# Residuals of two projections: transposed by VectorE in 32x32 blocks instead of by TensorE

### What is the reference?

```python
h = jnp.concatenate([meta, x], axis=1)      # 16 + 256 tokens of 2048, float32
u = rmsnorm(h, attn_norm_w[l])
...                                          # recurrence and attention give m
h = h + m @ w_out[l]                         # out projection, residual h
u = rmsnorm(h, ffn_norm_w[l])
a = causal_dwconv(u @ w_ffn_gate[l], ffn_conv_w[l], ffn_conv_b[l])
h = h + (jax.nn.silu(a) * (u @ w_ffn_up[l])) @ w_ffn_down[l]   # down projection, residual h
return rmsnorm(h, final_norm_w)[:, N_META:]
```

### What does the change do?

The TensorE transposes of both residuals are gone. For the out projection GpSimd loads `x` in pieces of 32 channels (128 bytes) so that 32x32 blocks lie where a block transpose of VectorE puts them right (`x_sh`; `xm_sh` for the two meta tokens); VectorE turns them (`xt`, `xm`) and adds them as it takes the sum out of PSUM. For the down projection VectorE turns each finished `h_res` tile into `h_sh`, ScalarE's queue stores it in pieces of 128 bytes to `h_spill` in memory, and GpSimd loads it token by token over `h_res` as `h_tok`; VectorE adds the first half's banks to it. The loops of ScalarE and VectorE over the 16 out units are unrolled.

```diff
-        x_st = [at(f"x_st{a}", BIAS + 3072 * a, [P, 3, 256]) for a in range(2)]
+        x_sh = [at(f"x_sh{a}", (BIAS, R[4])[a], [P, 4, SEQ]) for a in range(2)]
+        xt = [at(f"xt{a}", BIAS + 4096 + 1024 * a, [P, SEQ]) for a in range(2)]
+        xm_sh = at("xm_sh", R[7] + 5184, [P, KT, 32])
+        xm = at("xm", R[4] + 4096, [P, KT, 32])
+        h_sh = [at(f"h_sh{a}", R[4] + 6144 + 1024 * a, [P, SEQ]) for a in range(4)]
...
+        x_blocks = x[0].rearrange("(b j) (k a i) -> a j k b i", j=32, a=4, i=32)
+        meta_blocks = meta_tokens.rearrange("j (k a i) -> a j k i", a=4, i=32)
+        h_blocks = h_spill.rearrange("(b j) (k a i) -> a j k b i", j=32, a=4, i=32)
...
-            def x_panel(slot, cols):
-                pool.dma_start(x_st[slot][:, 1:3, :], x_rows[:, :, cols]).then_inc(x_st_in[slot], 16)
-                pool.dma_start(x_st[slot][P - 2:P, 0, :], meta_tokens[T0:META, cols]).then_inc(x_st_in[slot], 16)
+            def x_quad(q):
+                for a in range(4):
+                    for k in range(4):
+                        pool.dma_start(x_sh[q % 2][32 * a:32 * a + 32, k, :].rearrange("j (b i) -> j b i", i=32),
+                                       x_blocks[a, :, 4 * q + k, :, :]).then_inc(x_sh_in[q % 2], 16)
...
-            for b in range(2):
-                steps.link(pool, pool.memset(x_st[b][:, 0, :], 0.0))
-                x_panel(b, slice(256 * b, 256 * b + 256))
-            with pool.Fori(0, 3) as i:
-                steps.enter(i, 8)
-                for b in range(2):
-                    pool.wait_ge(xt_turned, 4 * i + (2 * b + 2))
-                    x_panel(b, ds(512 * i + (512 + 256 * b), 256))
-                    for a in range(2):
-                        squares(4 * i + (2 * b + a), ds(4 * i + (2 * b + a), 1))
-            steps.leave(3)
-            for n in range(12, 16):
+            pool.wait_ge(projected, U_MERGE)
+            pool.wait_ge(ya_ready, 9)
+            pool.memset(xm_sh[:], 0.0).then_inc(xm_zeroed, 1)
+            x_quad(0)
+            pool.wait_ge(xm_zeroed, 1)
+            for a in range(4):
+                pool.dma_start(xm_sh[32 * a:32 * a + 2, :, :], meta_blocks[a, T0:META, :, :]).then_inc(xm_in, 16)
+            pool.wait_ge(projected, U_OUT)
+            x_quad(1)
+            for n in range(16):
+                if n in (4, 8):
+                    pool.wait_ge(xt_turned, n)
+                    x_quad(n // 4 + 1)
                 if n == 15:
                     pool.tensor_copy(spare[:, 5:6], ssq[:, 0:1]).then_inc(ssq_ready, 1)
                 squares(n, slice(n, n + 1), n == 15)
+            pool.wait_ge(u2h_ready, 16)
+            pool.wait_ge(u2l_ready, 16)
+            for a in range(4):
+                pool.wait_ge(h_out[a], 4 * 64)
+            pool.wait_ge(ssq_ready, 2)
+            for c in range(2):
+                pool.dma_start(h_tok[c][:], h_spill[:, 1024 * c:1024 * c + 1024].rearrange("(t p) n -> p t n", p=P))\
+                    .then_inc(h_in, 16)
...
-                    if u % 2 == 0:
-                        pe.wait_ge(x_st_in[u // 2], 32 * i + 32)
                     pe.wait_ge(out_free, 4 * i + (u + 1))
-                    bank = ps[6 + u % 2]
-                    for t in range(3):
-                        ins = mm(bank[:, P * t:P * t + P], x_st[u // 2][:, t, P * (u % 2):P * (u % 2) + P], ident[:],
-                                 is_transpose=True, start=(t == 0), stop=False, skip_group_check=True)
-                    ins.then_inc(xt_turned, 1)
                     pe.wait_ge(lo_ready, 4 * i + (n + 1))
                     for k in range(KT):
                         if u == 0 and k >= 14:
                             pe.wait_ge(m_ready, k + 1)
-                        acc = bank[:, P - 2:P - 2 + TQ]
-                        mm(acc, w_hi[n % 4][:, k, :], m_hi[:, k, :], start=False, stop=False, skip_group_check=True)
-                        mm(acc, w_hi[n % 4][:, k, :], m_lo[:, k, :], start=False, stop=False, skip_group_check=True)
-                        ins = mm(acc, w_lo[n % 4][:, k, :], m_hi[:, k, :], start=False, stop=(k == KT - 1),
-                                 skip_group_check=True)
+                        ins = products(ps[6 + u % 2][:, 0:TQ], n % 4, (k,), lambda k: m_hi[:, k, :],
+                                       lambda k: m_lo[:, k, :])
                     ins.then_inc(projected, 1)
...
-                def residual(c, u, t):
-
-                    for g in range(4):
-                        mm(ps[down_bank(0, c, u, t)][:, P * g:P * g + P],
-                           h_res[:, 8 * c + 2 * g + u, 2 + P * t:2 + P * t + P], ident[:], is_transpose=True,
-                           start=(g == 0), stop=False, skip_group_check=True)
-
                 def down(j, t, half=half, u_down=u_down):
 
                     s = (u_down + j) % 4
                     for i in range(4):
                         c, f = down_at(j, i)
-                        if f == 0 and half == 0:
-                            residual(c, j % 2, t)
                         acc = ps[down_bank(half, c, j % 2, t)][:]
                         rows = slice(P * t, P * t + P)
-                        mm(acc, hid_hi[:, f, rows], down_hi[s][:, i, :], start=(f == 0 and half == 1), stop=False,
+                        mm(acc, hid_hi[:, f, rows], down_hi[s][:, i, :], start=(f == 0), stop=False,
                            skip_group_check=True)
...
-            def out_unit(i, u, split):
-                act.wait_ge(out_free, 4 * i + (u + 3))
-                activation(u2_hi[:, ds(4 * i + u, 1), :].rearrange("p a t -> p (a t)"),
-                           h_res[:, ds(4 * i + u, 1), :].rearrange("p a t -> p (a t)"), ACT.Copy,
-                           scale=vec_a[:, ds(4 * i + (V_FFN + u), 1)]).then_inc(u2h_ready, 1)
-                split()
-
-            loop(U_OUT, 4, 4, out_unit, early=1)
+            for u in range(16):
+                act.wait_ge(out_free, u + 3)
+                activation(u2_hi[:, u, :], h_res[:, u, :], ACT.Copy, scale=vec_a[:, V_FFN + u:V_FFN + u + 1])\
+                    .then_inc(u2h_ready, 1)
+                ahead(U_OUT + u + 1)
+                act.wait_ge(h_turned, u + 1)
+                for a in range(4):
+                    act.dma_start(h_blocks[a, :, u, :, :],
+                                  h_sh[u % 4][32 * a:32 * a + 32, :].rearrange("j (b i) -> j b i", i=32))\
+                        .then_inc(h_out[u % 4], 16)
...
-            with dve.Fori(0, 4) as i:
-                for u in range(4):
-                    m = U_OUT + u
-                    dve.wait_ge(projected, 4 * i + (m + 1))
-                    h = h_res[:, ds(4 * i + u, 1), :].rearrange("p a t -> p (a t)")
-                    v.tensor_copy(h, ps[6 + u % 2][:, P - 2:P - 2 + TQ]).then_inc(out_free, 1)
-                    dve.wait_ge(u2h_ready, 4 * i + (u + 1))
-                    v.scalar_tensor_tensor(u2_lo[:, ds(4 * i + u, 1), :].rearrange("p a t -> p (a t)"), h,
-                                           vec_a[:, ds(4 * i + (V_FFN + u), 1)],
-                                           u2_hi[:, ds(4 * i + u, 1), :].rearrange("p a t -> p (a t)").bitcast(F32),
-                                           ALU.mult, ALU.subtract).then_inc(u2l_ready, 1)
-                    ahead(4 * i + (m + 1), m + 1)
+            for u in range(16):
+                m, h = U_OUT + u, h_res[:, u, :]
+                if u == 0:
+                    dve.wait_ge(xm_in, 64)
+                    v.transpose(xm[:].rearrange("p k t -> p (k t)"), xm_sh[:].rearrange("p k t -> p (k t)"))\
+                        .then_inc(xm_turned, 1)
+                    dve.wait_ge(xm_turned, 1)
+                if u % 4 == 0:
+                    dve.wait_ge(x_sh_in[(u // 4) % 2], 256 * (u // 8) + 256)
+                v.transpose(xt[u % 2][:], x_sh[(u // 4) % 2][:, u % 4, :]).then_inc(xt_turned, 1)
+                dve.wait_ge(xt_turned, u + 1)
+                dve.wait_ge(projected, m + 1)
+                v.tensor_tensor(h[:, 0:2], ps[6 + u % 2][:, 0:2], xm[:, u, 0:2], ALU.add)
+                v.tensor_tensor(h[:, 2:TQ], ps[6 + u % 2][:, 2:TQ], xt[u % 2][:], ALU.add).then_inc(out_free, 1)
+                dve.wait_ge(u2h_ready, u + 1)
+                v.scalar_tensor_tensor(u2_lo[:, u, :], h, vec_a[:, V_FFN + u:V_FFN + u + 1], u2_hi[:, u, :].bitcast(F32),
+                                       ALU.mult, ALU.subtract).then_inc(u2l_ready, 1)
+                ahead(m + 1, m + 1)
+                if u >= 4:
+                    dve.wait_ge(h_out[u % 4], 64 * (u // 4))
+                v.transpose(h_sh[u % 4][:], h[:, 2:TQ]).then_inc(h_turned, 1)
...
                         if u == 3:
+                            if half == 0:
+                                for r in range(4):
+                                    dve.wait_ge(h_out[r], 4 * 64)
...
+                if half == 0:
+                    dve.wait_ge(h_in, 32)
+
```

(14 more changed lines are left out.)

### What did one profiled run look like?

The page is one execution under the profiler, slowest core; times in us unless marked ns, Lnnn a source line. Parts: engine busy times, 40 slices in busy tenths (PEclk is TensorE's granted clock), DMA queues, the critical chain, the costliest instruction groups (busy, mean ns, idle before and its releaser), DMA issues.

```text
span 1603.3 us, 29430 instructions
## 1 busy us (share of the span) xinstructions
PE 1590.7 (99%) x12222; PEld 1533.2 (96%) x12222; DVE 961.1 (60%) x1117; ACT 708.9 (44%) x741; POOL 91.9 (6%) x149
## 2 busy tenths in 40 slices
PE   9999999999999999999999999999999999999998
PEld 8999999999999999999999999999889999999886
DVE  7555778853355566766566666665445666666453
ACT  6333554544443345754435455544333334334342
POOL 1100050000000001111320000000000000000000
PEclk9999999999999999999999999999999999999999
DMA  7655565555555553577556565645455656565551
GB/s 236 207 158 166 162 200 178 179 178 178 178 162 185 183 158 106 176 231 239 182 170 203 164 198 169 201 165 191 178 206 172 198 171 195 166 200 193 200 209 54
DMA packets 244966, 290.36 MB, mean 181 GB/s; under 512 B 5665, under 2 KB 231186, under 8 KB 244498
## 3 DMA queue, kind: packets, MB, share of 16 engines
q1 hardware_dynamic: 238114, 278.78, 53.4%
q0 software_dynamic: 2176, 6.34, 1.2%
q10 hardware_dynamic: 4608, 4.23, 0.8%
HBM read 283.02 MB, written 6.32 MB: 180 GB/s over the span
## 4 chain that ended last, share of the span: by engine, by line
PE 98%; DVE 1%; ACT 0%; DMA 0%; issue 0%; SPq 0%; DVEq 0%; ACTq 0%
PE ps L616 25%; PE ps L617 24%; PE ps L618 24%; PE ps L1016 5%; PE ps L1015 5%; PE ps L1013 5%; PE ps L962 2%; PE ps L960 2%; PE ps L961 2%; PE ps L738 1%; PE ps L713 0%; PE ps L855 0%; PE ps L952 0%; DMA x_tok<-in_x_dram 0%; PE ps L748 0%; PE ps L1000 0%
## 5 line engine op out<-in xcount | busy, mean ns | idle before, releaser
L616 PE MATMUL ps<-u_hi,w_hi 128*128 128x258 f32 (+2 forms) x2944 | 841.0, 286 | 0.0
L617 PE MATMUL ps<-u_lo,w_hi 128*128 128x258 f32 (+2 forms) x2944 | 833.6, 283 | 0.0
L618 PE MATMUL ps<-u_hi,w_lo 128*128 128x258 f32 (+2 forms) x2944 | 833.2, 283 | 0.0
L1358 DVE TENSOR_TENSOR w_lo<-raw,w_hi 128x2048 fp32r<-128x2048 f32 x259 | 595.6, 2300 | 358.4 <-ACT w_hi L1057 358.1
L1057 ACT ACTIVATE w_hi<-raw 128x2048 fp32r<-128x2048 f32 x259 | 496.1, 1916 | 573.9 <-PE ps L618 411.5
L616 PEld LDWEIGHTS ps<-u_hi,w_hi 128*128 128x128 f32 x2944 | 555.5, 189 | 5.1 <-DVE z_qf L1458 2.5
L617 PEld LDWEIGHTS ps<-u_lo,w_hi 128*128 128x128 f32 x2944 | 555.4, 189 | 0.3
L618 PEld LDWEIGHTS ps<-u_hi,w_lo 128*128 128x128 f32 x2944 | 555.2, 189 | 0.0
L1013 PE MATMUL ps<-w_hi,hid_hi 128*128 128x512 f32 x352 | 137.7, 391 | 0.0
L1016 PE MATMUL ps<-w_lo,hid_hi 128*128 128x512 f32 x352 | 137.0, 389 | 0.0
L1015 PE MATMUL ps<-w_hi,hid_lo 128*128 128x512 f32 x352 | 137.0, 389 | 0.0
(11 more groups left out here) (288 smaller groups left out, 1280.0 us busy)
## 6 DMA issues: line engine op xcount, KB each, us to landing
raw<-in_w_in_dram SPq DMA_DIRECT2D x48, 2048.0 KB, 8.4
raw<-in_w_ffn_gate_dram SPq DMA_DIRECT2D x22, 2048.0 KB, 8.0
raw<-in_w_ffn_up_dram SPq DMA_DIRECT2D x22, 2048.0 KB, 8.0
raw<-in_w_ffn_down_dram SPq DMA_DIRECT2D x20, 2048.0 KB, 7.7
raw<-in_w_out_dram SPq DMA_DIRECT2D x8, 2048.0 KB, 8.9
raw<-in_w_branch_hgrn_dram SPq DMA_DIRECT2D x8, 1024.0 KB, 5.4
raw<-in_w_branch_dsa_dram SPq DMA_DIRECT2D x8, 1024.0 KB, 8.5
gate_spill<-gate_st ACTq DMA_DIRECT2D x32, 129.0 KB, 3.8
```

The lines of the kernel that those rows point to most:

```text
L616: mm(acc, w_hi[s][:, k, :], mov_hi(k), start=(k == first), stop=False)
L617: mm(acc, w_hi[s][:, k, :], mov_lo(k), start=False, stop=False)
L618: ins = mm(acc, w_lo[s][:, k, :], mov_hi(k), start=False, stop=(k == last))
L1358: v.tensor_tensor(w_lo[m % 4][:], raw[(m // 2) % 2][:, :, P * (m % 2):P * (m % 2) + P], w_hi[m % 4][:].bitcast(F32), ALU.subtract).then_in ...
```

### How fast was the old version?

| | |
|---|---|
| median of 3 executions | 1605.2 us (1605.15 to 1605.24) |
| the profiled execution | 1604.96 us, its span 1603.3 us |
| busy, TensorE matmul | 1590.7 us, 99% |
| busy, VectorE | 961.1 us, 60% |
| busy, ScalarE | 708.9 us, 44% |
| chain of waits that ended last | TensorE 98%, VectorE 1% |
| granted TensorE clock | 0.998 |
| DMA, mean over the span | 181 GB/s |

### What was predicted before the run?

TensorE was taken to bound the kernel before and after; 1605.2 less 8.7 us of transposes plus 9 us of stalls gave about 1605.5, with contention 1606 us. Range: 8 in 10 between 1597 and 1617 us.

### Did it help?

New time over old: 1.0046, so close to no change.

With the change the kernel took 1612.6 us (median of five executions, 1612.25 to 1612.81) against 1605.2 us beside it, a ratio of 1.0046 with a 95% interval of 1.0034 to 1.0057: 7.4 us slower. The span of the profiled execution grew from 1603.3 to 1611.2 us.

What follows compares the result with a forecast made beforehand.

Steps and rivals of the forecast that it cites:

- What leaves TensorE is worth 8.7 us: Removed transposes on TensorE: 5.3 us over 16 out units plus 3.4 us over eight down banks, counting in full.
- The loop of VectorE and ScalarE overtakes TensorE and stalls it: Out stage: a unit of about 6.6 us on VectorE and ScalarE against 5.8 on TensorE, about 9 us of new stalls.
- The two banks and the wait for 15 of 16 remainders hide some 4 us of the lag: Out stage and MLP's start: these hide only some 4 us of the lag of 16 times 0.8 us.
- The two turns and the adds make a unit 6.6 us: VectorE's out unit: turns of about 0.4 us each, an add and a wait, some 1.0 us on top of 5.67.
- ScalarE's four stores can only lengthen it: Out units: four stores per unit on ScalarE can only lengthen the lag; no size of their own, within contention to 1606.
- The 128-byte pieces beside the weight loads lengthen it: Transfers beside the weight loads: small pieces can only lengthen the lag; no size of their own, within contention to 1606.
- the other side: Out stage: turns short or overlapping waits for ScalarE, unit within 5.8 us, no stall, 1596.5 us; faster by over 0.2%: 0.30.

### Why the time came out as it did, and where the prediction stood

The main cause is the place of the stores in ScalarE's order. In the change ScalarE issues four stores of each turned tile between that tile's turn and the next tile's `u_hi`. This takes 1.8 to 2.3 us of every out unit, and it closes a loop of store issue, `u_hi`, `w_hi`, `w_lo` and turn of 6.99 us, against 5.8 us of products on TensorE. Issued one unit later, with nothing else changed, the same stores run beside the weight rounding, the unit falls to 5.88 us, and the kernel takes 1596.2 us instead of 1612.6 us.

Point by point:

- *What leaves TensorE is worth 8.7 us.* The size held, 5.3 us in the out units and 3.4 us at the down banks. With the out projection's half of the change alone the kernel took 1599.8 us and gained 5.5 us; the stretch with the down projection became 3.7 us shorter in the trace; and with the stores moved the whole change gained 9.1 us. That it counts in full did not hold for the change as made. Its condition, that no other engine takes over, failed in the out stage, and there the 5.3 us was worth nothing: the down projection's half alone, in which TensorE still transposes `x`, took 1612.3 us, the whole 1612.6 us.
- *The loop of VectorE and ScalarE overtakes TensorE and stalls it.* Right in kind. TensorE waited 8.8 us for PSUM banks and 3.2 us for the remainder `u_lo` at the MLP's start. The nine waits at banks cost more than their idle time: at one with 0.88 us idle the next product came 1.17 us after the last and the one after it 0.21 us later, against 0.12 us each, 1.14 us in all, so some 11 us for the nine. At the MLP's start a product came 3.48 us after the last, 3.4 us late, and then the products stepped by 0.215 us instead of 0.12 us for some 3 us, 1.5 us more. In the sum of squares for the norm the products over `h_sq` started 0.96 us after those over `ssq` ahead of them, against 0.43 us before, 0.5 us more. Together that is an estimate of 16.5 us, and the stage itself says 16.8 us: 11.5 us lost net plus the 5.3 us of removed transposes.
- *The two banks and the wait for 15 of 16 remainders hide some 4 us of the lag.* This held. Put into the prediction's own sum, the measured unit gives 16 times 1.19 us (6.99 less 5.8) less 4, some 15 us, an estimate close to the 14.4 us lost at the banks and at the MLP's start. So the sum was built rightly, and the length of the unit in it was wrong.
- *The two turns and the adds make a unit 6.6 us.* This term was too large. The two turns measured 0.44 and 0.40 us, close to the 0.4 us taken from a copy, and with the adds they take 0.87 us of the unit where 1.0 us was added. But the 5.67 us that they were added to held a weight remainder of 2.66 us, one of six long ones among the 16 units before; the other ten took 2.29 us, and with the change all do. And `u_lo` starts 0.99 us after the sum where it was 1.33 us after the copy; why was not tried. With the stores out of the way VectorE's unit, all turns and adds in it, is 5.88 us, and TensorE never waits for it.
- *ScalarE's four stores can only lengthen it.* This is the step that failed: a direction without a size of its own, for which, with the pieces, the sum held 0.5 us of contention (1605.5 to 1606). The stores' issue was the term that carried the outcome. About 1.1 us of each unit (6.99 against 5.88 us) hangs on it, and 16.4 us of the time. The forecast took 9 us of stalls from the turns, which by themselves bring none.
- *The 128-byte pieces beside the weight loads lengthen it.* They did not. With the stores moved, all pieces are still there, the stores take 12.8% of the DMA engines' time from 750 to 850 us, and the time is the best of all. Weight panels land 1 us later there than before, but no engine waits for that, and it is not the stores that do it: with the down projection's half alone, stores and all, a panel lands after 8.9 us, with the pieces of `x` alone after 10.3 us, before after 9.0 us.

So 1606 us, with 1597 to 1617 us as its range, came close to 1612.6 us on the right kind of mechanism and with the wrong member of the loop as its cause: one term 0.7 us per unit too large, the other all but left out. That the two errors go opposite ways is luck: 9 us of stalls were laid to the turns, which bring none, and at most 0.5 us to the issue, which is worth 16.4 us. The time given for the other side, 1596.5 us, is what the kernel takes, within 0.3 us, once the stores are moved.

The Trainium skill, "DMA: Bandwidth & Descriptors", section "Issuing engines are not separate DMA queues", says that initiating transfers on several engines saves only the time in which a sequencer initiates them, and that this is usually small beside the transfer. The trace agrees on the sizes: one store's issue takes 0.47 us (median of 64) and its landing 4.0 us. It does not follow that the issue can be left out of a sum: only the issue lies on the path that sets the end, and its place is worth 16.4 us.

### What carries over to other kernels?

When two engines pass a tile back and forth, write the loop down with everything that each does in order between two hand-overs, the issue of transfers too, and compare its length with the unit of the engine that bounds the kernel. A store that nobody waits for soon belongs behind the next piece of work that somebody does wait for, so that the queue issues it while the engine computes. And once a loop sets the pace, what is taken off the bounding engine in that stage is worth nothing until the loop is shorter again.

### What did the runs show of the hardware beyond that?

The issue of a transfer on ScalarE does not go by its bytes. One tile's view, of the stores of the turned tiles in the kernel after (times in ns, least, median and most), and the tile's view of the earlier gate stores in the kernel before:

```profile
L1307 ACTq DMA_DIRECT2D h_spill<-h_sh x64: 309/472/1322, 761.4 to 869.5; - x64
```

```profile
L1231 ACTq DMA_DIRECT2D gate_spill<-gate_st x32: 338/338/386, 232.9 to 440.2; - x32
```

The 32 KB stores in 128-byte pieces took 0.47 us each (median; 0.31 to 1.32 us), the 129 KB gate stores 0.34 us. Up to the fifteenth unit, four stores took 1.81 to 1.85 us of issue in seven units and 2.00 to 2.30 us in eight. In seven of these eight SyncE had issued a weight load 0.2 to 0.4 us before, as at 768.10 us ahead of the stores at 768.32 us, and in none of the seven short ones; that the load is what stretches the issue was not tried by itself. The issue holds up what stands behind it in ScalarE's order (`u_hi` starts 0.04 us after an issue of 1.82 us has ended), but not the computation that has already begun: with the stores a unit later, 1.77 us of issue lay under one 1.90 us activation.

TensorE's clock after a wait, by windows of the kernel after (the columns are busy time of TensorE's products and weight loads, of VectorE, ScalarE and GpSimd, then the granted clock, the DMA share and GB/s):

```profile
858.00:862.00 4.00, 3.64 (x21) 3.24 (x20) 3.17 (x5) 0.00 (x0) 0.61 (x1) 0.72 0.88 264
862.00:866.00 4.00, 4.00 (x32) 3.94 (x33) 1.88 (x2) 2.32 (x2) 0.00 (x0) 1.00 0.10 17
```

After standing idle for 3.2 us TensorE ran, from about 856.9 us, at the lower of its two levels, 1.2 GHz, products 0.215 us apart, until about 860.1 us, and then at 2.4 GHz again. The waits of 0.5 to 1.3 us at the banks show no such fall: the windows up to 854 us have a granted clock of 1.00.

VectorE's weight remainder of 128x2048 took 2.29 us in each out unit after and 2.29 to 2.72 us before; the longer ones began while a GpSimd addition of the squares (`ssq`) was under way. After, three remainders had GpSimd's work beside them too, but had begun first: there they kept their 2.29 us, and GpSimd's `h_sq` took 2.01 to 2.53 us instead of 0.62 us. The Trainium skill, "VectorE: DVE Perf Modes", section "The TRN2 errata — SBUF-src ops pay a fixed extra latency per instruction", gives 2291 ns for a float32 add of 2048 elements a partition; the trace agrees with the undisturbed 2.29 us. That the two engines hold each other up, and that the order in which they begin decides which one waits, was not tried by itself.
